# Latent attention over the prompt by pairs of heads: value products of two heads alternating between the halves of TensorE's output partitions, scores four heads ahead

**Profile.** The page is one execution under the profiler, slowest core; times in us unless marked ns, Lnnn a source line. Parts: engine busy times, 40 slices in busy tenths (PEclk is TensorE's granted clock), DMA queues, the critical chain, the costliest instruction groups (busy, mean ns, idle before and its releaser), DMA issues.

```text
span 1941.1 us, 33651 instructions
## 1 busy us (share of the span) xinstructions
PE 1873.9 (97%) x12512; PEld 1774.3 (91%) x12512; DVE 889.1 (46%) x1240; ACT 532.2 (27%) x998; POOL 603.8 (31%) x246
## 2 busy tenths in 40 slices
PE   7899999999999999999999999999999999999995
PEld 6898877799999999999999888779999999999994
DVE  5464443277543134224747454425764422431357
ACT  3244344312211121112222543433122111211122
POOL 2322310033333333333433122012333333333343
PEclk9999999999999999999999999999999999999997
DMA  5223512342222222222222342134322222222223
GB/s 166 98 68 111 139 67 79 104 154 91 76 76 73 71 73 76 76 76 76 87 89 66 111 117 93 49 104 139 136 76 70 71 75 76 76 76 76 76 76 119
DMA packets 60016, 175.02 MB, mean 90 GB/s; under 512 B 7704, under 2 KB 13496, under 8 KB 59768
## 3 DMA queue, kind: packets, MB, share of 16 engines
q1 hardware_dynamic: 59928, 173.89, 27.5%
HBM read 155.22 MB, written 19.43 MB: 90 GB/s over the span
## 4 chain that ended last, share of the span: by engine, by line
PE 89%; DVE 5%; issue 2%; ACT 1%; DMA 1%; SPq 1%; POOL 0%; DVEq 0%; ACTq 0%; POOLq 0%
PE acc L1002 62%; PE acc L929 12%; PE psU L899 2%; PE acc L985 2%; PE psU L885 1%; PE psU L909 1%; DVE sum_x L1252 1%; DVE h_hi L1469 1%; PE psS L864 1%; PE psU L911 1%; PE acc L864 1%; PE acc L1075 1%; PE acc L1090 1%; DMA rel_rows<-rel_row 1%; PE psU L848 1%
## 5 line engine op out<-in xcount | busy, mean ns | idle before, releaser
L506 POOL TENSOR_TENSOR w_lo<-w_raw,w_hi 128x1024 fp32r<-128x1024 f32 x236 | 592.2, 2510 | 1317.1 <-ACT w_hi L528 1317.1
L528 ACT ACTIVATE w_hi<-w_raw 128x1024 fp32r<-128x1024 f32 x236 | 250.0, 1059 | 1060.3 <-PE acc L1002 1012.6
L1002 PE MATMUL acc<-h_hi,w_hi 128*128 128x320 f32 x1664 | 381.0, 310 | 0.5 <-DVE tmp L1373 0.5
L1002 PE MATMUL acc<-h_lo,w_hi 128*128 128x320 f32 x1664 | 379.7, 309 | 0.0
L1002 PE MATMUL acc<-h_hi,w_lo 128*128 128x320 f32 x1664 | 379.4, 309 | 0.0
L1002 PEld LDWEIGHTS acc<-h_hi,w_hi 128*128 128x128 f32 x1664 | 278.9, 188 | 1.8 <-issue 1.3
L1002 PEld LDWEIGHTS acc<-h_lo,w_hi 128*128 128x128 f32 x1664 | 278.7, 188 | 0.0
L1002 PEld LDWEIGHTS acc<-h_hi,w_lo 128*128 128x128 f32 x1664 | 278.6, 188 | 0.0
L1002 PE MATMUL acc<-act_hi,w_hi 128*128 128x320 f32 x704 | 160.5, 309 | 2.2 <-DVE act_lo L1492 2.2
L1002 PE MATMUL acc<-act_lo,w_hi 128*128 128x320 f32 x704 | 160.3, 309 | 0.0
L1002 PE MATMUL acc<-act_hi,w_lo 128*128 128x320 f32 x704 | 160.2, 309 | 0.0
(11 more groups left out here) (219 smaller groups left out, 2558.3 us busy)
## 6 DMA issues: line engine op xcount, KB each, us to landing
w_raw<-in_w SPq DMA_DIRECT2D x240, 512.0 KB, 3.3
gates<-gate SPq DMA_DIRECT2D x32, 320.0 KB, 2.2
tmp<-gates SPq DMA_DIRECT2D x32, 320.0 KB, 3.2
cb_t<-in_cb_t SPq DMA_DIRECT2D x16, 256.0 KB, 3.2
cb_v<-in_cb_v SPq DMA_DIRECT2D x16, 256.0 KB, 2.9
xT<-in_xT SPq DMA_DIRECT2D x8, 320.0 KB, 6.3
out_yT<-xT SPq DMA_DIRECT2D x8, 320.0 KB, 2.4
out_new_ckv<-ckvT SPq DMA_DIRECT2D x2, 640.0 KB, 3.9
```

Of the source, the lines that this page charges most:

```text
L506: pool.tensor_tensor(w_lo[:, s, :], w_raw[:, s, :], w_hi[:, s, :], ALU.subtract).then_inc(s_w_lo, 1)
L528: act.activation(w_hi[:, slot, :], w_raw[:, slot, :], ACT.Copy).then_inc(s_w_hi, 1)
L1002: last = pe.matmul(acc[:, m % 2, half, 0:HALF], w, x[:, half * HALF:(half + 1) * HALF], start=s0, stop=s1)
```

**Timings so far.**

| | us |
|---|---|
| time, median of 3 runs | 1946.3 (1945.57 to 1948.06) |
| span of the profiled execution | 1941.1 |
| TensorE busy | 1873.9 (97%) |
| VectorE busy | 889.1 (46%) |
| ScalarE busy | 532.2 (27%) |
| TensorE's share of the chain that ended last | 89% |
| granted TensorE clock | tenths at 9 in all slices but the last, which has 7 |

**Computes.**

```python
def mla_attention(q_nope, q_pe, k_nope, k_pe, v, q_pos, k_pos):
    scale = (NOPE_B + ROPE_B) ** -0.5
    kc = k_pos // CHUNK
    def block(args):
        qn, qp, qpos = args
        s = (jnp.einsum('bqhd,bkhd->bhqk', qn, k_nope)
             + jnp.einsum('bqhd,bkd->bhqk', qp, k_pe)).astype(jnp.float32) * scale
        s = jnp.where(kc[None, :] <= (qpos // CHUNK)[:, None], s, NEG)
        p = jax.nn.softmax(s, axis=-1)
        return jnp.einsum('bhqk,bkhd->bqhd', p.astype(v.dtype), v)
    ...
...
kv = (ckv_all @ w_ukv[l]).reshape(b, ckv_all.shape[1], H_B, NOPE_B + V_B)
ob = mla_attention(q_nope, q_pe, kv[..., :NOPE_B], kpe_all, kv[..., NOPE_B:], pos, k_pos_b)
```

**Modification.** The 32 jobs of a layer are taken by pairs on TensorE. For each pair the order is: score of j + 4, gate blocks of j, turn of j + 1, score of j + 5, gate blocks of j + 1, then the value products of both heads with each key block's matmul of the even head followed by that of the odd one, then the turn of j + 2. Four scores instead of three are made at the start. The gate blocks of a job are no longer split around the value product. In the samples' last product the loop over the two latent blocks is moved outside the loop over the two heads of a pair. No matmul is added or removed.

```diff
--- before.py
+++ after.py
@@ -887,29 +887,34 @@
                     last = pe.transpose(psT[0:DEC_SEQ, PAST:PAST + P], probs[:, s, PAST:KEYS_B], ident[:, :])
                 last.then_inc(s_turned, 1)
 
+            def pv_heads(l, j):
+
+                t, h = divmod(j - J_B, H_B)
+                pe.wait_ge(s_pT, l * JOBS + (j + 2))
+                if h == 0:
+                    pe.wait_ge(s_o, l * O_GROUPS + (O_B + t))
+                for i in range(t + 1):
+                    for s in range(2):
+                        r = slice(s * V_B, (s + 1) * V_B)
+                        last = pe.matmul(psO[r, (h // 2) * P:(h // 2 + 1) * P], vB[:, i, (h + s) * V_B:(h + s + 1) * V_B],
+                                         pT[:, s, i * P:(i + 1) * P], start=i == 0, stop=i == t, skip_group_check=True)
+                        if i == t:
+                            last.then_inc(s_pv, 1)
+
             def pv_b(l, j):
                 pe.wait_ge(s_pT, l * JOBS + (j + 1))
                 s = j % 2
-                if j < J_SB:
-                    t, h = divmod(j - J_B, H_B)
-                    if h == 0:
-                        pe.wait_ge(s_o, l * O_GROUPS + (O_B + t))
-                    r = slice((h % 2) * V_B, (h % 2 + 1) * V_B)
-                    for i in range(t + 1):
-                        last = pe.matmul(psO[r, (h // 2) * P:(h // 2 + 1) * P], vB[:, i, h * V_B:(h + 1) * V_B],
-                                         pT[:, s, i * P:(i + 1) * P], start=i == 0, stop=i == t, skip_group_check=True)
-                else:
-                    b = j - J_SB
-                    pe.wait_ge(bvalues_loaded[b % 4], l * (16 * DEC_BATCH // 4) + 16 * (b // 4 + 1))
-                    if b > 0:
-                        pe.wait_ge(s_o, l * O_GROUPS + (O_SB + b))
-                    for a in range(KC):
-                        out = psO[:, a * P:(a + 1) * P]
-                        for i in range(KC):
-                            pe.matmul(out, cb_v[:, b % 4, i, a * P:(a + 1) * P], pT[:, s, i * P:(i + 1) * P],
-                                      start=i == 0, stop=False, skip_group_check=True)
-                        last = pe.matmul(out, cvn[:, b, a * P:(a + 1) * P], pT[0:DEC_SEQ, s, PAST:PAST + P],
-                                         start=False, stop=True, skip_group_check=True)
+                b = j - J_SB
+                pe.wait_ge(bvalues_loaded[b % 4], l * (16 * DEC_BATCH // 4) + 16 * (b // 4 + 1))
+                if b > 0:
+                    pe.wait_ge(s_o, l * O_GROUPS + (O_SB + b))
+                for a in range(KC):
+                    out = psO[:, a * P:(a + 1) * P]
+                    for i in range(KC):
+                        pe.matmul(out, cb_v[:, b % 4, i, a * P:(a + 1) * P], pT[:, s, i * P:(i + 1) * P],
+                                  start=i == 0, stop=False, skip_group_check=True)
+                    last = pe.matmul(out, cvn[:, b, a * P:(a + 1) * P], pT[0:DEC_SEQ, s, PAST:PAST + P],
+                                     start=False, stop=True, skip_group_check=True)
                 last.then_inc(s_pv, 1)
 
             def gate_blocks(l, g, blocks):
@@ -957,6 +962,25 @@
                         gate_blocks(l, g, range(k + before, k + n))
                     if j + 1 < last:
                         turn(l, j + 1)
+
+            def head_jobs(l):
+
+                for j in range(J_B, J_B + 4):
+                    score_b(l, j)
+                gate_blocks(l, GATE_B, range(KD))
+                turn_b(l, J_B)
+                for j in range(J_B, J_SB, 2):
+                    for e in (j, j + 1):
+                        if j + 4 < J_SB:
+                            score_b(l, e + 4)
+                        g, k, n = gate_part(e) or (0, 0, 0)
+                        if n:
+                            gate_blocks(l, g, range(k, k + n))
+                        if e == j:
+                            turn_b(l, j + 1)
+                    pv_heads(l, j)
+                    if j + 2 < J_SB:
+                        turn_b(l, j + 2)
 
             def pair(l, i, unit, tile_, hi, lo, n_k, last_wait=None):
 
@@ -1094,7 +1118,7 @@
                 pe.wait_ge(q_moved, l * 32 + 32)
                 pe.wait_ge(s_spread, l * 16 + 16)
                 pe.wait_ge(s_kcopy, l * (H_B // 2) + H_B // 2)
-                jobs(l, J_B, J_SB, score_b, turn_b, pv_b, 3, GATE_B, range(KD))
+                head_jobs(l)
                 gate_blocks(l, GATE_SB, range(4))
 
                 pe.wait_ge(heads_loaded, l * 16 + 16)
@@ -1123,11 +1147,12 @@
 
                 pe.wait_ge(uv_loaded, l * 16 + 16)
                 pe.wait_ge(s_o, l * O_GROUPS + O_GROUPS)
-                for h in range(H_B):
-                    r = slice((h % 2) * V_B, (h % 2 + 1) * V_B)
+                for h2 in range(0, H_B, 2):
                     for a in range(KC):
-                        last = pe.matmul(psS[r, 0, (h // 2) * P:(h // 2 + 1) * P], w_uv[:, a, h * V_B:(h + 1) * V_B],
-                                         o_lat[:, a, h, :], start=a == 0, stop=a == KC - 1, skip_group_check=True)
+                        for h in (h2, h2 + 1):
+                            r = slice((h % 2) * V_B, (h % 2 + 1) * V_B)
+                            last = pe.matmul(psS[r, 0, (h // 2) * P:(h // 2 + 1) * P], w_uv[:, a, h * V_B:(h + 1) * V_B],
+                                             o_lat[:, a, h, :], start=a == 0, stop=a == KC - 1, skip_group_check=True)
                 last.then_inc(s_obs, 1)
                 gate_blocks(l, GATES - 1, range(KD))
```

**Outcome.** Change in run time: -1.3%.

The kernel after the change takes 1922.9 us (median of four runs, 1919.19 to 1926.92) against 1947.2 us of the kernel before in the same comparison. The ratio is 0.9868, with an interval from 0.9849 to 0.9888. On the 1946.3 us of the table before that is 1920.6 us (1946.3 times 0.9868), a gain of 25.7 us; the two medians give 24.3 us.

A forecast was written before the change was run, and what follows sets the result against it. TensorE was taken to bound the heads' stage and what follows. Savings of 8.5 and 3 us, less waits of about 1 and 0.5, left 10 us a layer, 20 for both: 1926.5 us, range 1922 to 1933.

The forecast's parts named there:

- TensorE sets the pace of the stage: Stage of the prompt's heads: TensorE is busy 105.20 of 110 us, so a matmul saved there is time saved.
- Halves working at once: Value products of the prompt's heads: two halves overlap, 160 records at 0.109 less 0.056 us, 8.5 us a layer.
- Sixteen runs of value products instead of 32: Prompt's heads: fewer runs save part of the fixed 0.22 us each, some 0.2 us, 3 us a layer.
- New waits against it: Last four heads lose about 1 us a layer waiting for copies, the fourth query tile perhaps another 0.5 us.
- The samples' last product gains nothing: Samples' last product: already at 0.06 us a record, so its new order brings nothing.
- The fear that the halves would not overlap in one bank: Value products: no overlap, turns wait 0.7 us for each of 16 pairs, 1957 us; chance of slower 0.03.

**Why the prediction was right in its cause and short in its sum.**

TensorE does four kinds of work in the stage of the prompt's heads: scores, gate blocks (parts of a projection that fill the time between the heads), turns (the transposes of the probabilities) and value products. The main cause of the measured gain is that two value products that write different halves of the 128 output partitions run on TensorE at the same time. Sixteen float32 records of two heads (a float32 matmul stands in the profile as two records) take 1.09 us, the time that eight of one head took before. With the same pairs and the same alternation, but both heads in one half, they take 1.96 us and the kernel 1937.4 us instead of 1922.9; the stage of the heads in a layer grows from 93.2 to 100.9 us. So 7.7 of the 12.2 us gained in a layer hang on the two halves. The other 4.5 us come with the order of the pairs.

Point by point, for one layer. Times by kind of work are sums in us from one start to the next in the timeline of TensorE, less its waits.

| | before | pairs, one half | after |
|---|---|---|---|
| value products | 22.2 | 19.8 | 11.3 |
| gates and scores together | 68.6 | 65.6 | 65.9 |
| turns | 10.0 | 10.3 | 10.3 |
| waits | 4.6 | 5.2 | 5.7 |
| stage | 105.4 | 100.9 | 93.2 |

- TensorE sets the pace of the stage, so a matmul saved is time saved: held. The value products fell by 10.9 us and the stage by 12.2. The stages of both layers together give 24.4 us, and the medians of the kernel 24.3.
- Halves working at once, 160 records at 0.109 less 0.056 us, 8.5 us: held. From one half to two the value products fall from 19.8 to 11.3 us, 8.5 us. The evidence was in the kernel before: a product of the samples, which changed halves every two matmuls, already ran at 0.06 us a record. The Trainium skill, page "TensorE: Matmul & The Clock Gate", section "Part 3: Packing small matmuls — row/col tiling", says that matmuls with few output columns run concurrently when their outputs start in different column groups; by this rule the trace agrees, with a factor of 2.0 for two halves ((1.96 - 0.22) / (1.09 - 0.22)).
- Sixteen runs of value products instead of 32, so sixteen starts fewer, 3 us: a bit too much. With both heads in one half, where only this acts on them, the value products fell by 2.4 us (22.2 to 19.8).
- New waits against it, 1.5 us: too much in the balance, and partly by luck. Waits rose by 1.1 us, from 4.6 to 5.7. Among the last four heads, which have no scores left, turns now wait 0.78 us twice for a copy and products 0.69 us twice, where three products waited 0.69 us before: 0.9 us more, for about 1 forecast. The first products of the third and fourth tile wait 0.27 and 0.50 us for their copies, and waits for normalised probabilities and for a gate rose by 0.9 us. Against that, 1.3 us in which the first product of three tiles had waited for the tile before to be copied out are gone, and so is a wait of 0.2 us at the first head; no term of the forecast stood for these.
- What the sum left out is the step that failed: it priced only the value products and the waits, and took the gate blocks and scores around them as fixed. They fell by 2.7 us (68.6 to 65.9), 1.3 us of it in the gates and 1.4 in the scores, as fewer of them stand next to a value product. These are lines of TensorE's timeline in the kernel before:

```profile
260.97 0.65 PE L899 MATMUL psU<-pT,vB 128*64 128x128 f32 x4
261.55 0.56 PE L929 MATMUL acc<-h_hi,w_hi 128*128 128x320 f32 x2
261.95 0.45 PE L929 MATMUL acc<-h_lo,w_hi 128*128 128x320 f32 x2
262.24 0.46 PE L929 MATMUL acc<-h_hi,w_lo 128*128 128x320 f32 x2
...
262.76 0.60 PE L864 MATMUL psS<-kB,qB 96*128 96x256 f32 x2
263.00 0.64 PE L929 MATMUL acc<-h_hi,w_hi 128*128 128x320 f32 x2
263.48 0.46 PE L929 MATMUL acc<-h_lo,w_hi 128*128 128x320 f32 x2
...
269.14 0.60 PE L864 MATMUL acc<-kB,qB 96*128 96x256 f32 x2
269.78 0.65 PE L899 MATMUL psU<-pT,vB 128*64 128x128 f32 x4
```

A gate block behind a value product starts its second pair of records 0.40 us after the first (261.55 to 261.95 us), within a run it is 0.29 us (261.95 to 262.24). A score of 256 columns takes 0.64 us to the next start with a value product behind it (269.14 to 269.78) and 0.24 with a gate block behind it (262.76 to 263.00), of which the gate block gives back 0.19 (0.48 to its second pair). In a layer of the kernel before, 18 gate runs stood right behind a value product and ten scores right ahead of one; in the kernel after it is one gate run and two scores. In the kernel before, with nothing changed but the gate blocks issued whole ahead of the value product, gates and scores fell by 1.7 us, waits by 0.8, the turns took 1.0 more, and the stage took 103.9 us instead of 105.4. So uncut gate blocks alone take 1.7 us off gates and scores, but only 0.7 when the dearer turns are counted in, where the whole change has 2.7 and 2.4. That the rest comes from sixteen interruptions instead of 32 is argued from the order; it does not hang on the halves, as gates and scores took 65.6 us with the pairs in one half too.

The Trainium skill, page "TensorEngine Tiling (Array Packing)", section "Key Properties", says that a change of the tiling mode drains TensorE; the 0.11 us more at a return from 64 to 128 output columns agree in kind, though no run here separates a drain from another cost of the start, and a gate block behind a score, which has 128 output columns itself, starts slower as well (0.48 us).
- The samples' last product gains nothing: held, 2.02 to 1.97 us.
- The fear that the halves would not overlap in one bank, 1957 us: refuted, the same bank takes both. Even its setting without overlap, pairs in one half, was faster than before (1937.4 us), as a wait for a copy had been put at 0.7 us for each of sixteen turns of a layer, and two turns had one (0.78 us each). The terms of that fear do not give its time either: 22.4 us of waits less 6.4 us of starts on 1946.3 us make 1962 us.

The balance: 8.5 + 3 - 1.5 was forecast, 10 us a layer; measured were 8.5 + 2.4 - 1.1 + 2.7, less 0.3 for the turns, 12.2 us. The 2.2 us a layer that were missing put the time by the measured ratio, 1920.6 us, below the range that began at 1922. That the forecast came as near as this owes something to errors that cancel: 0.6 us too much for the starts beside 0.4 us too much for the waits.

The fourth score ahead had no part in the gain: with the scores made three heads ahead the stage took 92.6 us instead of 93.2. Alternation matmul by matmul matters only for longer runs: with the two heads of a pair one after the other in their two halves the kernel took 1927.1 us. Pairs with runs of one or two matmuls on a half lost nothing, a pair with runs of four took 1.58 us instead of 1.09.

**What to carry to other kernels.**

Products with 64 output columns should be issued so that neighbours write different halves of the partitions, in runs of at most two float32 matmuls on a half (shown here for matmuls that stream 128 columns); look first for a product in the same trace that already does so, as its time for a record is the price to expect. When a change takes the interruptions out of a stream of wide matmuls, price the starts of that stream too, not only the work that was moved: here that was 2.7 us a layer beside 8.5. Where the last jobs of a pipeline have nothing left to hide their copies, one more piece of work held back for them (here a score, 0.6 us a layer) can be worth more than one issued earlier.

**What the runs showed of the hardware that I had not expected.**

- Two halves in one bank, both accumulating, cost nothing beside one: 1.09 us for 16 records on two halves and for 8 on one.
- Work on the other half is taken up before the run on the first has ended: at a change of half about 3.5 records overlap, an estimate at 0.109 us a record and 0.22 us for the start, whether the runs have three, four or eight matmuls (1.15, 1.58 and 3.33 us for the two runs). I had expected two at most. What sets this number was not tried and stays open.
- A weight load of 512 KB, which lands 3.3 us after its issue in the median, took 7.7 to 9.9 us at one place of the chain that ended last in five of seven profiled executions (besides one of 7.1 to 7.5 us near the start of all seven), and where it fell varied. In four of them it fell between the stages of the two layers, and that stretch took 840.1 to 842.1 us, where it took 837.6 to 838.6 us in the three others. The stages of the heads were untouched: 93.2 us in both layers, with such a load ending 10 us ahead of the second.
